# A chunked state-space scan worked one chunk ahead, with its decay exponentials built from broadcast cumulative sums

## The chip, the cores and the metric

The kernel runs on one core of one Trainium2 chip, in one launch. The metric is the device time of that launch in microseconds. The kernel before took 2804.77 us (median of three runs, 2800.13 to 2804.89).

## What is computed

The reference is one inference step of a two-layer decoder trunk: a Mamba-2 layer (the state-space scan of this case), then a layer of dilated sliding-window attention. 1024 prompt tokens and 8 sequences of 8 sample tokens go through it. The change touches only the scan. Cut to that:

```python
acum = jnp.cumsum(dt * A.reshape(g, r), axis=2)               # chunks of 128 tokens, 32 heads in 4 groups
seg = acum[:, :, :, None] - acum[:, :, None, :]
decay_ls = jnp.exp(jnp.where(causal, seg, -jnp.inf))
xdt = x * dt[..., None]
cb = jnp.einsum('bclgn,bcsgn->bclsg', C, B)
y_diag = jnp.einsum('bclsgr,bcsgrp->bclgrp', cb[..., None] * decay_ls, xdt)
decay_end = jnp.exp(acum[:, :, -1:] - acum)
states = jnp.einsum('bcsgn,bcsgrp->bcgrpn', B, xdt * decay_end[..., None])
# scan over the chunks: h = h * exp(acum[-1]) + states, h_in is the state ahead of a chunk
y_off = jnp.einsum('bclgn,cbgrpn->bclgrp', C, h_in) * jnp.exp(acum)[..., None]
y = y_diag + y_off + x * d_skip                                # then silu(z) gate and grouped RMSNorm
```

## The kernel before

Five programs run side by side, one for each engine (TensorE, VectorE, ScalarE, GpSimd, and SP, which only issues DMAs), each in the order in which it is written, and they meet at semaphores. `alone(eng)` is a semaphore increment on its own that carries the waits written ahead of it. All products are fp32 or, split in a high and a low part, three fp32r matmuls.

Ahead of the scan the step sizes dt and their products with A are made for all 32 heads (`dtv`, `dta`), and from these by matmuls against triangles the cumulative sums and their Exps (`ea`, `dec`, `dend`; L2096 to L2120, L1982 to L1992, L2238 to L2247).

Then a loop runs over 4 groups of 8 heads (`Fori` on every engine). In each group:
- the x, B and C columns are projected (L2256 to L2262, six blocks), convolved on VectorE (L2136 to L2158) and go through Silu into `xbc`; the weights come in on SP's queue and are split by ScalarE (`wxh`, L2000, L2033) and VectorE (`wxl`, L2126);
- nine chunks are scanned: eight of 128 prompt tokens (c = 0 to 7) and one of the 64 sample tokens (c = LC = 8).

In a chunk, TensorE does in this order: four transposes of x (L2299), a transpose of B (L2305), the product C.B (L2306), the product that turns `mix` into segment sums (L2312), the 24 matmuls of the gate z (L2273 to L2275; chunk 0's is done ahead of the scan), the transposes of y of the chunk before (`turn_y`, L2287), y_off from the state `hT` (L2364), y_diag (L2368, sixteen short matmul records for 8 heads) and the new state, here called y_state (L2374, into bank 7).

ScalarE copies x and B out of PSUM (`xt` L2046, `btok` L2052), makes the Exp of the segment sums in one pass of 1024 columns (L2055), Silu of z (L2059), copies the turned y (L2039), and makes the sum of squares of y (L2073). Exp and Silu lie in two function tables, so each chunk loads two.

VectorE makes `cbm` = C.B times the triangle (L2167), `xdt` (L2171), M = Exp times `cbm` over all heads (L2175, in place in `mix`), then the y chain: y_off times ea (L2194), plus y_diag (L2195), plus the skip product in `xt` (L2197), times `zs` (L2199); then the state (L2202, L2203), the mean (L2205) and, behind GpSimd's root, the normed y, called yn (L2207). Behind that comes the next chunk.

GpSimd does the skip product (L1942, in place in `xt`), `xdtd` = xdt times decay to the chunk's end (L1949), the product that feeds the next chunk's segment sums (`decay_sums`, L1929, 1024 columns) and the root (L1957).

`mix` has two buffers; `xt`, `btok`, `cbm`, `xdt`, `xdtd` have one. SP stores each turned y to DRAM (`store_y`, L1878), and loads and stores the sample states.

Of the kernel before, what the change touches and what calls it, by code (L numbers as in the profile page):

```python
# [31 lines left out]
D = 1024  # L32
# [13 lines left out]
CK = 4  # L46
# [84 lines left out]
def trunk_kernel(nc, a, o, s):  # L131

    outer = ExitStack()
    with outer:
# [92 lines left out]
        def con(name, rows=P):  # L227
# [25 lines left out]
        ea = sb("ea", [P, NT, NH])  # L253
        dend = sb("dend", [P, NT, NH])
# [3 lines left out]
        xt = sb("xt", [P, GW])  # L258
        btok = sb("btok", [P, DS])
        cbm = sb("cbm", [P, P])  # L260
# [9 lines left out]
        xdt = sb("xdt", [P, GW])  # L270
# [11 lines left out]
        sdec = sb("sdec", [P, XF, NSEQ])  # L282
        tiny = xbc[:, 3:5, :].rearrange("p a b -> p (a b)")[:, 0:5 * NT * NH].rearrange("p (a b) -> p a b", a=5)
        dtT = xbc[:, CF - 1, :]

        cw_rows = xdt[0:(CK + 1) * CONVF, 0:P]
# [24 lines left out]
            x_full xt_ready bc_full btok_ready cbm_ready sum_ready seg_full e_ready m_ready z_full z_ready  # L311
# [4 lines left out]
        q = {n: sem(n) for n in names.split()}  # L316
        wx_landed = [sem(f"wx_landed{i}") for i in range(2)]
# [642 lines left out]
        hp_landed = [sem(f"hp_landed{i}") for i in range(3)]  # L960
# [278 lines left out]
        def stage6_tensor(pe):  # L1239
# [594 lines left out]
        def _(sp):  # L1834
# [12 lines left out]
            sp.wait_ge(u_ready, NT)  # L1847
            with sp.Fori(0, NG) as g:
                for f in range(2, CF + 2):
# [31 lines left out]
                for c in range(LC):  # L1881
                    store_y(c)
# [29 lines left out]
        def _(pool):  # L1912
# [10 lines left out]
            def decay_sums(g, c, n):  # L1923

                r = ROWS[c]
                alone(pool)
                tri = con("tri" if c < LC else "tri8", r)[:, 0:r]
                out = mix[0:r, c % 2, 0:HG * r].rearrange("p (h l) -> p h l", h=HG)
                pool.tensor_tensor(out, over(tri, r, HG, r), bc(dta[0:r, c, bass.ds(g * HG, HG)], r, HG, r),  # L1929
                                   ALU.mult).then_inc(q["sum_ready"], 1)  # L1930

            with pool.Fori(0, NG) as g:
                for c in range(NT):
                    n = g * NT + c
                    r = ROWS[c]
                    if c == 0:
                        pool.wait_ge(q["yd_full"], n)
                        decay_sums(g, 0, n)
                    v = xt[0:r, :].rearrange("p (h d) -> p h d", h=HG)
                    pool.wait_ge(q["xdt_ready"], n + 1)  # L1940
                    alone(pool)
                    pool.tensor_tensor(v, v,  # L1942
                                       bc(vec[0:r, bass.ds(g * HG + 2 * NH, HG)], r, HG, HD), ALU.mult).then_inc(q["skip_ready"], 1)
                    if c:
                        pool.wait_ge(q["st_full"], g * LC + c)
                    else:
# [16 lines left out]
        def _(act):  # L1963
# [22 lines left out]
            act.activation(vec[:, NH:2 * NH], vec[:, NH:2 * NH], ACT.Exp).then_inc(q["acum_ready"], 1)  # L1986
            act.wait_ge(q["acum_full"], 2)
# [441 lines left out]
```

## Time and profile before

| | us |
|---|---|
| median of three runs | 2804.77 |
| lowest and highest | 2800.13, 2804.89 |
| the profiled execution | 2815.09 |
| its span in the trace | 2813.3 |
| TensorE busy in it | 2530.9 |
| VectorE busy | 1402.5 |
| ScalarE busy | 1044.5 |
| GpSimd busy | 397.6 |

All durations of the rows come from the profiled execution. Its span runs from the first to the last instruction; the 1.8 us between span and time lie around it. The four groups with their scans take up the stretch from 99 to about 1030 us of the span; the rest of the span is the second half of layer one and the attention layer, which the change doesn't touch. In a row of the timeline a matmul's end is modelled and matmuls overlap, so starts are compared with starts.

### The profile page before, as it was taken

What the parts mean: (1) busy time and instruction counts of PE and PEld (TensorE: products, weight loads), DVE (VectorE), ACT (ScalarE), POOL (GpSimd) and SP (SyncE); (2) the same over time, 40 slices, a digit from 0 to 9 for tenths busy, and PEclk for the clock granted to TensorE, in tenths of its full rate; (3) what the DMA queues carried; (4) which work ended last, traced back from release to release, by engine and by line L of the source; (5) the groups of instructions that cost most, each with busy time, mean ns of one, the idle gap of its engine ahead of it and who ended that gap; (6) DMA issues with size and microseconds to landing.
All of it is one profiled execution on the core that took longest, in us unless ns stands there. A gap on an engine that the chain in (4) does not pass through costs nothing.

```text
span 2813.3 us, 38754 instructions
## 1 busy us (share of the span) xinstructions
PE 2530.9 (90%) x12894; PEld 2064.7 (73%) x12894; DVE 1402.5 (50%) x3098; ACT 1044.5 (37%) x2179; POOL 397.6 (14%) x295
## 2 busy tenths in 40 slices
PE   4799799799989959999999999997998987778999
PEld 4777587596677737887788888886897876556776
DVE  3365455455545632333364577740666663237541
ACT  3244235224324521332332233331666774333221
POOL 0014004103202400000031233311000000001100
PEclk8899899899989979999999999998999998888999
DMA  3110220221121056322023322322233347444310
GB/s 105 57 42 24 84 66 21 61 72 38 43 81 46 23 182 177 83 82 100 31 95 118 125 107 73 108 77 79 64 84 84 87 103 223 127 136 151 132 56 20
DMA packets 215087, 243.59 MB, mean 87 GB/s; under 512 B 29831, under 2 KB 155647, under 8 KB 213912
## 3 DMA queue, kind: packets, MB, share of 16 engines
q1 hardware_dynamic: 214936, 241.60, 28.3%
q8 instruction: 92, 1.51, 0.2%
q14 instruction: 59, 0.48, 0.1%
HBM read 176.21 MB, written 69.14 MB: 87 GB/s over the span
## 4 chain that ended last, share of the span: by engine, by line
PE 64%; issue 17%; DVE 5%; DMA 5%; POOL 4%; SPq 3%; ACT 2%; POOLq 0%; DVEq 0%; ACTq 0%
PE bank L726 6%; PE bank L728 6%; PE bank L727 6%; PE bank L2259 4%; PE bank L2261 4%; PE bank L2260 3%; PE bank L1751 3%; PE bank L1733 3%; PE bank L651 2%; PE bank L653 2%; PE bank L652 2%; PE bank L1716 2%; POOL mix L1929 2%; POOL xdtd L1949 2%; PE bank L1826 1%
## 5 line engine op out<-in xcount | busy, mean ns | idle before, releaser
L726 PE MATMUL bank<-wh,uH 128*128 128x512 f32 x792 | 308.5, 389 | 0.0
L728 PE MATMUL bank<-wh,uL 128*128 128x512 f32 x792 | 308.1, 389 | 0.0
L727 PE MATMUL bank<-wl,uH 128*128 128x512 f32 x792 | 308.1, 389 | 0.0
L1548 ACT ACTIVATE sc<-sc,nmx 128x128 f32<-128x128 f32 (+1 forms) x384 | 169.7, 443 | 102.5 <-DVE nmx L1635 101.4
L2259 PE MATMUL bank<-uH,wxh 128*128 128x364 f32 (+1 forms) x576 | 193.2, 335 | 15.4 <-issue 10.5
L2261 PE MATMUL bank<-uH,wxl 128*128 128x364 f32 (+1 forms) x576 | 192.1, 333 | 6.0 <-issue 6.0
L2260 PE MATMUL bank<-uL,wxh 128*128 128x364 f32 (+1 forms) x576 | 192.6, 334 | 0.0
L728 PEld LDWEIGHTS bank<-wh,uL 128*128 128x128 f32 x792 | 148.6, 188 | 30.9
L727 PEld LDWEIGHTS bank<-wl,uH 128*128 128x128 f32 x792 | 148.7, 188 | 30.8
L726 PEld LDWEIGHTS bank<-wh,uH 128*128 128x128 f32 x792 | 148.7, 188 | 30.7
L1751 PE MATMUL bank<-kT,qT 128*128 128x128 f32 (+1 forms) x768 | 165.3, 340 | 1.3 <-ACT qT L1517 1.3
L1733 PE MATMUL bank<-vv,pT 128*128 128x64 f32 x1120 | 148.3, 268 | 0.1
L651 PE MATMUL bank<-woh,yh 128*128 128x512 f32 x288 | 114.4, 397 | 33.8 <-DVE wol L836 29.1
L1733 PEld LDWEIGHTS bank<-vv,pT 128*128 128x128 f32 x1120 | 141.9, 194 | 0.8 <-DVE pT L1615 0.3
L639 POOL TENSOR_TENSOR hs<-hs,mhalf 128x8 f32<-128x8 f32 (+1 forms) x54 | 108.5, 2009 | 237.0 <-DVE hs L888 237.0
L1631 DVE CUSTOM_DVE_ANT_0 sc<-bank,win 128x256 f32<-128x256 f32 (+1 forms) x256 | 87.8, 380 | 105.5 <-PE bank L1751 92.5
L2273 PE MATMUL bank<-wzh,uH 128*128 128x512 f32 x288 | 125.2, 435 | 6.2 <-ACT raw L2027 6.2
L1942 POOL TENSOR_TENSOR xt<-xt,vec 128x512 f32<-128x512 f32 (+1 forms) x36 | 67.3, 1869 | 431.2 <-DVE xdt L2171 431.2
L2259 PEld LDWEIGHTS bank<-uH,wxh 128*128 128x128 f32 x576 | 111.0, 193 | 22.6 <-issue 17.5
L1751 PEld LDWEIGHTS bank<-kT,qT 128*128 128x128 f32 x768 | 119.0, 198 | 6.6 <-ACT qT L1517 1.7
L652 PE MATMUL bank<-wol,yh 128*128 128x512 f32 x288 | 113.4, 394 | 0.0
L653 PE MATMUL bank<-woh,yl 128*128 128x512 f32 x288 | 113.3, 393 | 0.0
(330 smaller groups left out, 5534.7 us busy)
## 6 DMA issues: line engine op xcount, KB each, us to landing
yin<-scratch_yT SPq DMA_DIRECT2D x16, 1024.0 KB, 5.9
wr<-in_a_in_w SPq DMA_DIRECT2D x8, 2048.0 KB, 10.0
wx<-in_m_in_w SPq DMA_DIRECT2D x26, 512.0 KB, 3.9
scratch_q<-rot SPq DMA_DIRECT2D x48, 256.0 KB, 2.0
qn<-scratch_q SPq DMA_DIRECT2D x48, 256.0 KB, 3.5
scratch_u<-ub SPq DMA_DIRECT2D x48, 256.0 KB, 2.9
u<-scratch_u SPq DMA_DIRECT2D x24, 512.0 KB, 5.3
h<-in_x_prompt SPq DMA_DIRECT2D x2, 4096.0 KB, 19.6
```

Source lines behind the costliest of these rows:

```text
L651: pe.matmul(to, yh[:, v % 2, k, :], woh[j][:, k, :], start=(k == 0), stop=False)
L652: pe.matmul(to, yh[:, v % 2, k, :], wol[j][:, k, :], start=False, stop=False)
L653: last = pe.matmul(to, yl[:, v % 2, k, :], woh[j][:, k, :], start=False, stop=(k == DIT - 1))
L726: pe.matmul(bank[:, t % 3, :], high, whigh, start=(k == 0), stop=False)
L727: pe.matmul(bank[:, t % 3, :], high, wlow, start=False, stop=False)
L728: last = pe.matmul(bank[:, t % 3, :], low, whigh, start=False, stop=(k == KT - 1))
L1548: last = act.activation(v, v, ACT.Exp, bias=nmx[:, sl, head(j, x):head(j, x) + 1], accum_out=mxs[:, sl, AH + head(j, x):AH + head(j, x) + 1])
L1733: last = pe.matmul(bank[:, 4 + hd // 8, (hd % 8) * HD:(hd % 8 + 1) * HD], pT4[:, st0 % 2, (x * kind + k) * P:(x * kind + k + 1) * P], vv[: ...
L1751: pe.matmul(bank[:, 2 * (st0 % 2) + x, 0:n], qT[:, sl, j, x, :], kT[:, sl, j // REP, 2 - kind:2, :].rearrange("p a n -> p (a n)"), start=T ...
L2259: pe.matmul(to, wxh[:, f % 2, k, :], uH[:, k, c0:c1], start=(k == 0), stop=False)
L2260: pe.matmul(to, wxh[:, f % 2, k, :], uL1[:, k, c0:c1], start=False, stop=False)
L2261: last = pe.matmul(to, wxl[:, f % 2, k, :], uH[:, k, c0:c1], start=False, stop=(k == KT - 1))
```

## The change

- The two large matmuls per chunk that made the segment sums go, and so does GpSimd's product that fed them. Instead the negative cumulative sums are turned once (9 matmuls and three ScalarE copies ahead of the loop, `acT`), stored to a DRAM scratch `acum`, and SP loads for each chunk the rows of its 8 heads, broadcast to all partitions, into `mix` (512 KB for a full chunk). VectorE bounds them by the partition's own negative sum (`nacg`; a maximum in place of the causal mask), and ScalarE makes the Exp head by head, with that sum as its bias (8 Exps of 128 columns).
- `xt`, `btok`, `cbm` and `xdt` get two buffers. x, B, C.B (`turn_x`), the copies (`take_x`), `cbm`, `xdt` (`spread`), the bound (`bound_decay`) and the Exps (`decay`) of chunk c+1 are written into chunk c. Those of chunk 0 stand ahead of the loop over chunks.
- M moves from VectorE to GpSimd, behind `xdtd`, the skip product and the root of the chunk before.
- On TensorE the z product comes first in a chunk, then `turn_x` of the next, then the turned y.

The diff, cut to its core:

```diff
@@ SP
+            sp.wait_ge(q["turned_ready"], 5)
+            for g in range(NG):
+                sp.dma_start(s["acum"][g].rearrange("t h l -> h t l"),
+                             acT[g * HG:(g + 1) * HG, :].rearrange("h (t l) -> h t l", t=NT)).then_inc(q["cw_loaded"], 16)
+            sp.wait_ge(q["cw_loaded"], 48 + 16 * NG)
+            def load_decay(g, c):
+                r = ROWS[c]
+                src = s["acum"][bass.ds(g, 1), c, :, 0:r]
+                sp.dma_start(mix[0:r, c % 2, 0:HG * r].rearrange("p (h l) -> p h l", h=HG),
+                             src.broadcast_to([r, HG, r])).then_inc(decay_landed[c % 2], 16)
             with sp.Fori(0, NG) as g:
+                sp.wait_ge(q["yd_full"], g * NT)
+                load_decay(g, 0)
+                load_decay(g, 1)
...
                 for c in range(LC):
+                    if c + 2 < NT:
+                        sp.wait_ge(q["yd_full"], g * NT + c + 1)
+                        load_decay(g, c + 2)
                     store_y(c)
@@ GpSimd
                     pool.wait_ge(q["xdt_ready"], n + 1)
                     if c:
                         pool.wait_ge(q["st_full"], g * LC + c)
...
                     pool.tensor_tensor(xdtd[0:r, :] ...)
+                    pool.tensor_tensor(v, v, bc(vec[...]), ALU.mult).then_inc(q["skip_ready"], 1)
-                    if c + 1 < NT:
-                        decay_sums(g, c + 1, n + 1)
-                    pool.wait_ge(q["msy_ready"], n + 1)
-                    pool.tensor_tensor(ybuf[0:r, 2:3], ybuf[0:r, 1:2], mhalf[0:r, 0:1], ALU.pow).then_inc(q["ry_ready"], 1)
+                    if c:
+                        root(n - 1, P)
+                    pool.wait_ge(q["e_ready"], n + 1)
+                    pool.wait_ge(q["cbm_ready"], n + 1)
+                    alone(pool)
+                    pool.tensor_tensor(mv, mv, over(cbm[0:r, c % 2, 0:r], r, HG, r), ALU.mult).then_inc(q["m_ready"], 1)
+                root(g * NT + LC, ROWS[LC])
@@ ScalarE, ahead of the loop
+            act.wait_ge(q["acum_full"], 3)
+            for x in range(3):
+                w = min(4 * P, NT * P - 4 * P * x)
+                last = act.activation(acT[:, 4 * P * x:4 * P * x + w], bank[0:NH, 1 + x, 0:w], ACT.Copy, scale=-1.0)
+            last.then_inc(q["turned_ready"], 1)
@@ ScalarE, in a group
+                act.copy(nacg[:, :, :], nac[:, :, bass.ds(g * HG, HG)]).then_inc(q["cwg_ready"], 1)
...
+                def take_x(c, n):
+                    act.wait_ge(q["x_full"], n + 1)
+                    act.wait_ge(q["gated"], n - 1 if c else n)
+                    act.copy(xt[0:r, c % 2, :], bank[0:r, 2, :]).then_inc(q["xt_ready"], 1)
+                    act.wait_ge(q["bc_full"], n + 1)
...
+                    act.copy(btok[0:r, c % 2, :], bank[0:r, 1 + 2 * (c % 2), 0:DS]).then_inc(q["btok_ready"], 1)
+                def decay(c, n):
+                    act.wait_ge(q["sum_ready"], n + 1)
+                    for hh in range(HG):
+                        v = mix[0:r, c % 2, hh * r:(hh + 1) * r]
+                        last = act.activation(v, v, ACT.Exp, scale=-1.0, bias=nacg[0:r, c, hh:hh + 1])
+                    last.then_inc(q["e_ready"], 1)
+                decay(0, g * NT)
                 for c in range(NT):
+                    if c == 0:
+                        take_x(c, n)
+                    act.wait_ge(q["z_full"], n + 1)
                     act.wait_ge(q["gated"], n)
-                    act.wait_ge(q["seg_full"], n + 1)
-                        act.activation(mix[:, c % 2, :], bank[:, 2:4, :]..., ACT.Exp).then_inc(q["e_ready"], 1)
+                    alone(act)
                     act.activation(zs[0:r, :], bank[P - r:P, 4, :], ACT.Silu).then_inc(q["z_ready"], 1)
+                    if c + 1 < NT:
+                        take_x(c + 1, n + 1)
                     if c:
                         turn(c - 1, n - 1)
+                    if c + 1 < NT:
+                        decay(c + 1, n + 1)
@@ VectorE
+            chain(dve.memset(nac[:, :, :], 0.0))
+                dve.tensor_scalar(nac[0:r, :, :]..., bank[0:r, 5, c0:c1], -1.0, None, ALU.mult)
+            def bound_decay(g, c):
+                dve.wait_ge(decay_landed[c % 2], 16 * (5 - c % 2) * g + 16 * (c // 2 + 1))
+                dve.tensor_tensor(v, v, bc(nacg[0:r, c, :], r, HG, r), ALU.max).then_inc(q["sum_ready"], 1)
             low_x(0, 0)
+            dve.wait_ge(q["cw_loaded"], 48 + 16 * NG)
...
                 low_x(g + 1, 0)
+                bound_decay(g, 0)
+                def spread(c, m):
+                    dve.wait_ge(q["btok_ready"], m + 1)
+                    dve.tensor_tensor(cbm[0:r, c % 2, 0:r], bank[0:r, 1 + 2 * (c % 2), DS:DS + r], ...).then_inc(q["cbm_ready"], 1)
+                    dve.wait_ge(q["xt_ready"], m + 1)
+                    dve.tensor_tensor(hv(xdt[0:r, c % 2, :]), hv(xt[0:r, c % 2, :]), ...).then_inc(q["xdt_ready"], 1)
+                spread(0, g * NT)
                 for c in range(NT):
-                    dve.tensor_tensor(mv, mv, over(cbm[0:r, 0:r], r, HG, r), ALU.mult).then_inc(q["m_ready"], 1)
+                    if c + 1 < NT:
+                        bound_decay(g, c + 1)
+                        spread(c + 1, m + 1)
@@ TensorE
+            for t in range(NT):
+                m = con("tri") if t < PT else con("tri8", r)[:, 0:r]
+                last = pe.matmul(bank[0:NH, 1 + t // 4, t % 4 * P:t % 4 * P + r], dta[0:r, t, :], m, start=True, stop=True)
+            last.then_inc(q["acum_full"], 1)
             pe.wait_ge(q["acum_ready"], 5)
+            pe.wait_ge(q["turned_ready"], 5)
...
+                turn_x(0, g * NT)
                 for c in range(NT):
-                    (x transposes, B transpose, C.B)
-                    pe.wait_ge(q["sum_ready"], n + 1)
-                            last = pe.matmul(bank[:, 2 + half, :], con("after"), mix[:, c % 2, 512 * half:512 * (half + 1)], start=True, stop=True)
+                    if c:
+                        multiply_z(c, n)
+                    if c + 1 < NT:
+                        turn_x(c + 1, n + 1)
                     if c > 1:
                         pe.wait_ge(q["yT_ready"], n - 1)
                     if c:
-                        multiply_z(c, n)
-                    if c:
-                        pe.wait_ge(q["xt_ready"], n + 1)
                         turn_y(c - 1, n - 1)
                     pe.wait_ge(q["gated"], n)
                     pe.wait_ge(q["m_ready"], n + 1)
```

## Rows read from the trace of the kernel before

**Rows 1.** Stretches (us): length, then busy us per engine; granted clock; DMA

```profile
416.00:505.00 89.00, 86.90 (x433) 65.06 (x434) 50.00 (x79) 44.83 (x66) 42.45 (x31) 1.00 0.08 24
190.00:195.00 5.00, 5.00 (x15) 3.34 (x16) 3.90 (x6) 1.14 (x4) 0.00 (x0) 0.50 0.02 5
528.00:536.00 8.00, 6.77 (x37) 4.11 (x36) 3.22 (x6) 1.17 (x2) 0.00 (x0) 1.00 0.35 105
```

**Rows 2.** Timeline of a middle chunk, group 2, TensorE: start us, us, instruction

```profile
454.84 1.89 PE L2368 MATMUL bank<-xdt,mix 128*128 128x64 f32 x16
...
456.57 1.08 PE L2374 MATMUL bank<-xdtd,btok 128*128 128x512 f32 x2
...
458.26 1.88 PE L2312 MATMUL bank<-mix,cst 128*128 128x512 f32 x4
...
459.57 0.79 PE L2273 MATMUL bank<-wzh,uH 128*128 128x512 f32 x1
...
460.43 0.40 PE L2275 MATMUL bank<-wzh,uL 128*128 128x512 f32 x1
...
465.49 0.60 PE L2287 MATMUL bank<-cst,square 128*128 128x128 f32 x4
...
466.78 1.45 PE L2368 MATMUL bank<-xdt,mix 128*128 128x64 f32 x12
```

**Rows 3.** The same chunk's timeline, VectorE and GpSimd: idle before, and its releaser, bracketed

```profile
456.86 0.69 DVE L2194 TENSOR_TENSOR square<-bank,ea 128x512 f32<-128x512 f32 x1 [4.08 <-PE bank L2368]
...
458.31 0.69 DVE L2197 TENSOR_TENSOR square<-square,xt 128x512 f32<-128x512 f32 x1
...
459.03 0.69 DVE L2199 TENSOR_TENSOR square<-square,zs 128x512 f32<-128x512 f32 x1
...
460.97 0.14 DVE L2205 TENSOR_SCALAR ybuf<-ybuf 128x1 f32<-128x1 f32 x1
...
461.76 0.75 DVE L2207 SCALAR_TENSOR_TENSOR square<-square,ybuf,gain 128x512 f32<-128x512 f32 x1 [0.65 <-POOL ybuf L1957]
...
463.50 1.23 DVE L2175 TENSOR_TENSOR mix<-mix,cbm 128x1024 f32<-128x1024 f32 x1 [0.18 <-ACT mix L2055]
...
463.59 2.03 POOL L1942 TENSOR_TENSOR xt<-xt,vec 128x512 f32<-128x512 f32 x1 [1.86 <-DVE xdt L2171]
```

**Rows 4.** Timeline ahead of the loop: cumulative sums

```profile
86.33 3.97 PE L2245 MATMUL bank<-dta,cst 128*128 128x32 f32 x18 [12.35 <-DVE dta L2113]
...
94.24 0.38 ACT L1989 ACTIVATE ea<-bank 128x256 f32<-128x256 f32 x1 [13.38 <-PE bank L2245]
```

**Rows 5.** Groups by form, ScalarE (busy, mean ns); DMA issues (us to landing)

```profile
L1548 ACT ACTIVATE sc<-sc,nmx 128x128 f32<-128x128 f32 x208 | 81.7, 394 | 33.3 <-DVE nmx L1635 32.1
...
wx<-in_m_in_w SPq DMA_DIRECT2D x26, 512.0 KB, 3.9
...
gain<-in_m_norm_w SPq DMA_DIRECT2D x4, 256.0 KB, 10.2
```

**Rows 6.** Timeline at the first group's end: root done, next product

```profile
320.84 2.49 DVE L2207 SCALAR_TENSOR_TENSOR square<-square,ybuf,gain 64x512 f32<-64x512 f32 x1 [0.64 <-POOL ybuf L1957]
320.89 1.90 POOL L1929 TENSOR_TENSOR mix<-cst,dta 128x1024 f32<-128x1024 f32 x1
```

**Rows 7.** Timelines of chunks 0 and 1: group 1, then group 2

```profile
187.78 3.06 PE L2368 MATMUL bank<-xdt,mix 128*128 128x64 f32 x16
...
203.04 1.89 PE L2368 MATMUL bank<-xdt,mix 128*128 128x64 f32 x16
...
413.59 1.23 DVE L2126 TENSOR_TENSOR wxl<-wx,wxh 128x1024 fp32r<-128x1024 f32 x1 [2.11 <-ACT wxh L2033]
...
415.88 1.04 POOL L1942 TENSOR_TENSOR xt<-xt,vec 128x512 f32<-128x512 f32 x1 [93.09 <-DVE xdt L2171]
...
419.03 1.89 PE L2368 MATMUL bank<-xdt,mix 128*128 128x64 f32 x16
...
430.96 1.22 PE L2368 MATMUL bank<-xdt,mix 128*128 128x64 f32 x10
```

More of the change, by code:

```diff
@@ L253, in trunk_kernel @@
         ea = sb("ea", [P, NT, NH])
+        nac = sb("nac", [P, NT, NH])
+        nacg = sb("nacg", [P, NT, HG])
         dend = sb("dend", [P, NT, NH])
@@ L257, in trunk_kernel @@
         ones = sb("ones", [P, P])
-        xt = sb("xt", [P, GW])
-        btok = sb("btok", [P, DS])
-        cbm = sb("cbm", [P, P])
+        xt = sb("xt", [P, 2, GW])
+        btok = sb("btok", [P, 2, DS])
+        cbm = sb("cbm", [P, 2, P])
         same = ExitStack()
@@ L316, in trunk_kernel @@
         q = {n: sem(n) for n in names.split()}
+        decay_landed = [sem(f"decay_landed{i}") for i in range(2)]
         wx_landed = [sem(f"wx_landed{i}") for i in range(2)]
@@ L959, in trunk_kernel @@
         BEFORE5 = 16 * NT
-        hp_landed = [sem(f"hp_landed{i}") for i in range(3)]
+        hp_landed = wx_landed + decay_landed[0:1]
+        HP0 = (48 * NG + 16, 48 * NG + 16, 16 * 5 * NG)
         kept = st_landed
@@ L1921, in _, with root @@
             pool.wait_ge(q["vec_loaded"], 64)
[L1923 to L1930, printed above, removed]
             with pool.Fori(0, NG) as g:
+                def root(n, r):
+                    pool.wait_ge(q["msy_ready"], n + 1)
+                    pool.tensor_tensor(ybuf[0:r, 2:3], ybuf[0:r, 1:2], mhalf[0:r, 0:1], ALU.pow).then_inc(q["ry_ready"], 1)
                 for c in range(NT):
@@ L2159, in _ @@
                 low_x(g + 1, 0)
+                bound_decay(g, 0)
                 dve.wait_ge(q["nw_landed"], g * 16 + 16)
+                def spread(c, m):
+                    r = ROWS[c]
+                    hv = lambda t: t.rearrange("p (h d) -> p h d", h=HG)
+                    dve.wait_ge(q["btok_ready"], m + 1)
+                    dve.wait_ge(q["m_ready"], m - 1 if c else m)
+                    alone(dve)
+                    dve.tensor_tensor(cbm[0:r, c % 2, 0:r], bank[0:r, 1 + 2 * (c % 2), DS:DS + r], con("tri" if c < LC else "tri8", r)[:, 0:r], ALU.mult).then_inc(q["cbm_ready"], 1)
+                    dve.wait_ge(q["xt_ready"], m + 1)
+                    dve.wait_ge(q["yd_full"], m - 1 if c else m)
+                    dve.wait_ge(q["xdtd_ready"], m - 1 if c else m)
+                    dve.tensor_tensor(hv(xdt[0:r, c % 2, :]), hv(xt[0:r, c % 2, :]), bc(dtv[0:r, c, bass.ds(g * HG, HG)], r, HG, HD), ALU.mult).then_inc(q["xdt_ready"], 1)
+                spread(0, g * NT)
                 for c in range(NT):
@@ L2288, in turn_y, with turn_x @@
                     last.then_inc(q["yT_full"], 1)
+                def turn_x(c, n):
+                    r = ROWS[c]
+                    cs = cols(c)
+                    b = 1 + 2 * (c % 2)
+                    pe.wait_ge(q["xt_ready"], n)
+                    alone(pe)
+                    for f in range(XF):
+                        last = pe.transpose(bank[0:r, 2, f * P:(f + 1) * P], xbc[:, f, cs], ident)
+                    last.then_inc(q["x_full"], 1)
+                    if c > 1:
+                        pe.wait_ge(q["btok_ready"], n - 1)
+                        pe.wait_ge(q["cbm_ready"], n - 1)
+                    alone(pe)
+                    pe.transpose(bank[0:r, b, 0:DS], xbc[:, XF, cs], ident)
+                    pe.matmul(bank[0:r, b, DS:DS + r], xbc[:, XF, cs], xbc[:, XF + 1, cs], start=True, stop=True).then_inc(q["bc_full"], 1)
+                turn_x(0, g * NT)
                 for c in range(NT):
@@ L2373, in _ @@
                         pe.wait_ge(q["btok_ready"], n + 1)
-                        pe.matmul(bank[:, 7, :], btok[:, :], xdtd[:, :], start=True, stop=True).then_inc(q["st_full"], 1)
+                        pe.matmul(bank[:, 7, :], btok[:, c % 2, :], xdtd[:, :], start=True, stop=True).then_inc(q["st_full"], 1)
                 pe.wait_ge(q["h0_ready"], g * NSEQ + NSEQ)
```

92 lines of the change are left out of this document (32 added, 60 removed).

## The prediction

> **What bounds the kernel now.** I read the busy time by stage first, then the order of time of one middle chunk of the scan, then the places where an engine was held up. In the scan of the second group TensorE is busy 86.90 of 89 us at a granted clock of 1.00 [rows 1]; the same 24 matmul lines repeat without a hole, and from one y_diag to the next (L2368, 454.84 to 466.78) it is 11.94 us [rows 2]. Nothing else is late in that chunk: y_diag starts at 466.78, and M, the product that it needs, was made by VectorE at 463.50 to 464.73 [rows 3]. So a middle chunk is worth TensorE's own work. There are 9 chunks in each of 4 groups; the first has no z product beside it, and there TensorE waits; the last (the samples) is a different chain.
>
> **What the change takes from TensorE.** The product that makes the segment sums (L2312, two fp32 matmuls, four passes) goes. It starts 1.31 us before z, and z's first record is 0.79 long where a later one is 0.40, because it waits 0.4 behind the last pass [rows 2]. So it costs 1.71 to 1.72 us, 0.43 a pass. TensorE alone would then need 11.94 - 1.72 = 10.22 us per chunk. The transposes and B.C that move one chunk ahead only change place.
>
> **What it puts in its place.** VectorE loses M (1.23 us [rows 3]) and gets a maximum of the same shape: no difference. ScalarE gets eight Exps of 128 columns for one of 1024; between 0.19 (half of the 256-column Exp [rows 4]) and 0.39 (the mean of a 128-column Exp that also accumulates [rows 5]) each, 1.5 to 3.2 us; I take 2.4. It is busy half of the time (44.83 of 89 us [rows 1]) and the Exps are a chunk ahead: nothing in the middle, but on the path in chunk 0. GpSimd loses one product of 1024 columns (L1929) and gets M, of the same shape: 1.90 us [rows 6]. But what it lost could be made any time in a chunk, and M cannot: it now stands in GpSimd's queue behind xdtd, the skip product and the root of the chunk before, and y_diag waits for it. SP gets a 512 KB load per chunk, between 3.9 us (wx, as many bytes) and 10.2 (the broadcast gain, behind a larger load) [rows 5].
>
> **The new chain in a middle chunk.** Set T = end of y_diag of chunk c-1 (456.73 in this chunk [rows 2]). Without contention: VectorE's y times ea starts at T+0.13, y plus xt at 1.58, y times zs at 2.30, the mean at 4.24, and yn at 5.03 [rows 3].
>
> GpSimd's and VectorE's instructions hold each other up where both read two tensors of SBUF. At 463.50 VectorE started M, GpSimd started the skip product at 463.59, and that took 2.03 us [rows 3] where it takes 1.04 alone [rows 7]: it began when VectorE was 0.15 us from its end. At the end of a group GpSimd's L1929 starts 0.05 us after yn, straight behind the root, and still it is yn that waits: 2.49 us [rows 6] instead of 0.75 [rows 3]. The row is one of three: so it is at every group end where L1929 follows the root. After the change M follows the root in every chunk, so yn will wait in every chunk.
>
> The walk: y_state ends at T+0.92 [rows 2] and lets GpSimd start xdtd at T+1.07 (0.15 for the hop; 0 to 0.5 is possible). It holds VectorE until T+1.97, so y plus xt ends at 2.66 and not 2.27. The skip product, asked for at 2.1, comes between y plus xt and y times zs (VectorE waits for its own result there, and asks later): from 2.51 to 3.40. y times zs then ends at 4.09, which is 1.10 us late. From its start to the mean is 1.93 and from there to yn's start 0.79 [rows 3]: the mean at 5.33, the root's end at 6.1. M: 6.1 to 8.0. yn begins 1.7 us later than it could and ends at 8.55. TensorE turns y at 8.69 (0.14 on, the hop that y times ea shows behind y_diag); by its own work it would be there at 7.04; turn, y_off and y_diag's start take 1.29 [rows 2], y_diag 1.89: next T at T+11.87. That is 0.07 less than now: in the middle chunks the 1.72 us are given back whole. Chunks 2 to 7 of 4 groups: 24 x -0.07 = **-2 us** (with the hop's bounds -6 to +10).
>
> The Trainium skill (SBUF — State Buffer, Who interferes with whom) says that a VectorE instruction with at most one SBUF input does not contend with GpSimd. No row here overlaps the PSUM-fed L2195 with GpSimd, so no run here shows it; if that were otherwise, xdtd would begin 0.3 us later and the sum would be some 8 us higher.
>
> **Chunk 0.** Here nothing can be prepared beforehand and the new chain is longer. In group 2 VectorE ends wxl at 414.82 [rows 7]. Now: maximum 1.23 (to 416.1); eight Exps 2.4 (418.5); xt and btok copies, which ScalarE reaches only after these, 0.9 by the 0.38 of a 256-column pass [rows 4] (419.4); cbm 0.3 and xdt 0.69 (420.4); the next chunk's maximum is at VectorE first and holds xdtd 1.1 us (421.5); xdtd 0.9 (422.4); skip with the next xdt in between 1.5 (423.9); M 1.9 (425.7). y_off at 425.8. By then TensorE has idled some 10 us. Group 1 shows what follows: the granted clock was 0.50 in 190:195 [rows 1], the 1.2 GHz level, after TensorE had waited for M, and y_diag took 3.06 instead of 1.89 [rows 7]. So y_off, two passes of 0.43, takes 1.7, and y_diag starts at 427.5 instead of 419.03 [rows 7]: +8.5. With y_diag at 3.0 and y_state at half clock too, chunk 1's walk is the one above with a later xdtd, 12.3 from T to T; the second y_diag starts 3.0 + 12.3 - 1.9 = 13.4 after the first: 440.9 against 430.96, **+9.9 us**. In groups 1, 3 and 4 the kernel before has the half clock already: 187.78 to 203.04 is 15.26 [rows 7], so there it is 8.5 + 13.4 - 15.26 = **+6.6** each. Together **+29.8** (bounds 22 and 38: the Exps, the clock).
>
> **Smaller parts.** Before the loop: 9 more fp32 matmuls (18 passes at 0.22 [rows 4] = 4.0), then three ScalarE copies (two of 512 columns, one of 128; 1.3) ahead of the Exps that already end the wait there [rows 4], and 0.9 of added VectorE work (two passes of 288 columns, by 0.69 for 512 [rows 3]): **+6 us** (4 to 7; the first x product waits for all of it). The store of these rows to DRAM and its wait lie beside the first x product of the loop; uncovered it would be some 3 us once. The sample chunk: VectorE's work there begins some 0.7 us later behind the longer yn, and GpSimd no longer holds it; I take **0**. At group ends no L1929 follows the root, yn isn't held: 3 x -1.7 = **-5** (it is the last thing ahead of the next group's x products). The copy nac to nacg (0.2 us) is hidden by these products. Queues: SP issues the loads behind y_diag and ahead of the y store that waits longer, so no load of weights is moved; VectorE waits for the load ahead of the y chain, and has 8.4 us for it.
>
> **Sum.** -2 + 29.8 + 6 - 5 = +29. Against the profiled execution (2815.1, span 2813.3) 2844; that execution lies 10.3 above the median of 2804.8, so **2834** in the measure of the runs. All low ends together give +15 (2820), all high ends +50 (2855).
>
> **Rivals.**
> 1. *The lock costs little, TensorE stays the bound.* If GpSimd's two short products slip in beside the y chain and M beside yn, the root is at T+4.5, M ready at 6.9, and TensorE's 10.22 holds: -1.65 x 24 = -40, another -14 from chunks 0 and 1: 2780. The point: with a middle chunk under 10.9 us the fixed costs (+30 over 28 chunks) are paid, and the change is faster. Against it: the rows with 2.03 and 2.49; for it: TensorE has no other late input. Half of it gives 2807. Chance 0.23.
> 2. *yn goes ahead of M.* The tie is 0.05 us. Then M ends at 8.6, y_off follows it, T+11.45: 2834 - 0.42 x 28 = 2822. Against it: three of three. Chance 0.10.
> 3. *The decay load lands late.* It is asked for at T and VectorE's maximum stands ahead of the next y chain, so from 8.4 us of landing each further one lengthens every chunk; at 10.2, 1.8 x 28 = 50: 2884. For it: the only broadcast load took 10.2; against: that one stood behind a 2 MB load, and wx in runs of 512 bytes took 3.9 [rows 5]. Chance 0.12. A fall of the clock in the new 1.6 us idle of each chunk would go the same way; in 528:536 TensorE was busy 6.77 of 8 us, a like share, and the granted clock was 1.00 [rows 1].
> 4. *The new order does not take hold* (chunk 0's work not ahead, costs and gains small): within 0.2%. Chance 0.05.
>
> **How the numbers follow.** Forecast 0.50 (2820 to 2855), and the rivals as given. Rival 1 splits in 0.17 faster and 0.06 about equal. So faster by over 0.2% (about what a measurement of this kernel can tell from no change) 0.17, within it 0.11, slower 0.72. The range from 2787 to 2858 leaves out the full form of rival 1 and most of rival 3.
>
> **What would show it.** In the profile of the changed kernel: y_diag to y_diag 11.7 to 12.1 in the middle; yn at 2.4 us in all chunks, waiting behind M; y plus xt and y times zs held by 0.4 and 0.7; TensorE idle 1.6 us before the turn of y. In chunk 0 y_off some 11 us behind wxl. The first x product 6 us later. If yn takes 0.75 and the period is 10.2 to 10.9, rival 1 holds and the prediction is wrong; if VectorE's maximum waits for a DMA, rival 3.

## The result, and the profile after

The changed kernel takes 2868.57 us (median of 4 runs, 2861.92 to 2870.76) against 2804.83 (4 runs, 2800.13 to 2810.55): **2.1% slower**, ratio 1.0211 [1.0187, 1.0235], some 59 us. The forecast was 2834 (2787 to 2858): the sign is right, the size half, and the time lies 11 us beyond the range.

The two profiled executions differ less, 2861.92 against 2815.09, because the stages behind the scan, which the change leaves alone, were 13 us shorter in the one of after (over the profiled executions of all runs they take 1787 to 1802 us). In the scan itself, by the start times of y_diag (line 2434 after, 2368 before), the change costs 60 us:

| stretch of the scan | forecast, us | measured, us |
|---|---|---|
| start of the program to the first y_diag | +14.5 | +15.0 |
| first to second y_diag, 4 groups | -4.1 | +0.1 |
| second to eighth y_diag (chunks 2 to 7), 4 groups | -1.7 | **+26.4** |
| eighth y_diag to the samples, 4 groups | 0 | +2.7 |
| samples to the next group's first y_diag, 3 times | +20.4 | +15.8 |
| sum | +29 | +60 |

So the middle chunks hold nearly all of the error. First, three stretches of after by engine (length, busy us per engine, granted clock, DMA): the start of chunk 0, a middle chunk as it should be, and one of the long ones.

```profile
202.75:208.75 6.00, 6.00 (x23) 4.80 (x22) 2.25 (x4) 0.00 (x0) 0.41 (x1) 0.54 0.14 57
217.20:229.60 12.40, 10.51 (x57) 8.27 (x56) 10.05 (x12) 7.57 (x17) 5.35 (x4) 1.00 0.21 64
267.30:281.70 14.40, 13.18 (x56) 10.41 (x55) 9.95 (x12) 7.06 (x16) 5.42 (x4) 0.80 0.17 55
```

The good chunk takes 12.40 us at a clock of 1.00 (2.4 GHz), and TensorE is busy for 10.51 of them. The long chunk has the same work on every engine and a mean clock of 0.80. Of the 24 middle chunks (chunks 2 to 7 of four groups, from the start of one y_diag to the next) 10 take 12.39 to 12.46 us, and 14 take 12.54 to 14.47.

Second, VectorE's and GpSimd's timelines in a good chunk, whose T (end of y_diag) is 231.49; they answer [rows 3].

```profile
232.34 0.69 DVE L2257 TENSOR_TENSOR square<-square,bank 128x512 f32<-128x512 f32 x1
233.06 1.20 DVE L2259 TENSOR_TENSOR square<-square,xt 128x512 f32<-128x512 f32 x1
234.30 1.42 DVE L2261 TENSOR_TENSOR square<-square,zs 128x512 f32<-128x512 f32 x1
...
237.76 2.83 DVE L2269 SCALAR_TENSOR_TENSOR square<-square,ybuf,gain 128x512 f32<-128x512 f32 x1 [0.66 <-POOL ybuf L1952]
```

```profile
232.67 1.05 POOL L1963 TENSOR_TENSOR xdtd<-xdt,dend 128x512 f32<-128x512 f32 x1 [5.05 <-PE bank L2440]
233.67 1.49 POOL L1967 TENSOR_TENSOR xt<-xt,vec 128x512 f32<-128x512 f32 x1
237.18 0.55 POOL L1952 TENSOR_TENSOR ybuf<-ybuf,mhalf 128x1 f32<-128x1 f32 x1 [2.02 <-DVE ybuf L2267]
237.69 2.36 POOL L1975 TENSOR_TENSOR mix<-mix,cbm 128x1024 f32<-128x1024 f32 x1
```

These rows show the walk of the forecast: y plus xt is held by xdtd (1.20, not 0.69), the skip product (L1967) slips in front of y times zs and holds that (1.42), and M (L1975) starts 0.07 us ahead of yn, which then takes 2.83. One number is new: M takes 2.36, where the forecast had 1.90.

Third, TensorE in three chunks that follow each other: the turn of y (L2355) with TensorE's idle before it, y_off (L2430), y_diag (L2434) and y_state (L2440).

```profile
253.09 0.63 PE L2355 MATMUL bank<-cst,square 128*128 128x128 f32 x4 [1.99 <-issue]
253.56 1.02 PE L2430 MATMUL bank<-gain,xbc 128*128 128x512 f32 x2
254.42 1.90 PE L2434 MATMUL bank<-xdt,mix 128*128 128x64 f32 x16
...
265.51 0.63 PE L2355 MATMUL bank<-cst,square 128*128 128x128 f32 x4 [2.00 <-issue]
265.97 1.59 PE L2430 MATMUL bank<-gain,xbc 128*128 128x512 f32 x2
267.35 3.51 PE L2434 MATMUL bank<-xdt,mix 128*128 128x64 f32 x16
270.66 2.02 PE L2440 MATMUL bank<-xdtd,btok 128*128 128x512 f32 x2
...
280.42 0.63 PE L2355 MATMUL bank<-cst,square 128*128 128x128 f32 x4 [1.22 <-issue]
```

```profile
265.97:272.70 6.73, 6.73 (x23) 4.84 (x22) 3.00 (x6) 4.32 (x10) 0.00 (x0) 0.52 0.22 68
```

Ahead of the turn of y TensorE is idle for 1.9 to 2.0 us in 20 of the 24 chunks, and for 0.8 to 1.2 in four that follow a slow one. (`issue` means that the profile names no releaser; the turn starts 0.1 us behind the end of yn: 237.76 and 2.83 make 240.59, and that chunk's turn starts at 240.69.) Behind the idle from 263.5 to 265.5 the granted clock falls to half (1.2 GHz; the mean of the stretch in the last row is 0.52): y_off takes 1.59 and not 1.02, y_diag 3.51 and not 1.90, y_state 2.02 and not 1.08. These three stand on the chain from y_diag to y_diag, so the two chunks that this fall touches take 12.93 and 14.40 us and not 12.41 each, 2.5 us more. The chunk behind them has a shorter idle (1.22), since TensorE itself was late.

### The profile page after: what moved, and what is told of

Same layout as the page of the kernel before. It is cut to its first block, busy times and chain, and to the rows that moved or that the text cites. A ratio compares the mean times of both kernels' runs of the same rounds, so it can differ in the third digit from the quotient of the medians.

```text
span 2860.1 us, 39026 instructions
## 1 busy us (share of the span) xinstructions
PE 2509.6 (88%) x12776; PEld 2063.9 (72%) x12776; DVE 1496.8 (52%) x3101; ACT 1099.2 (38%) x2438; POOL 394.3 (14%) x295
## 4 chain that ended last, share of the span: by engine, by line
PE 74%; issue 11%; DVE 5%; DMA 4%; SPq 2%; ACT 2%; POOL 1%; DVEq 0%; POOLq 0%; ACTq 0%
PE bank L730 6%; PE bank L732 6%; PE bank L731 6%; PE bank L2327 4%; PE bank L2328 3%; PE bank L2329 3%; PE bank L1756 3%; PE bank L1738 3%; PE bank L2434 3%; PE bank L655 2%; PE bank L657 2%; PE bank L656 2%; PE bank L1721 2%; PE bank L2341 2%; PE bank L2343 2%
## 5 line engine op out<-in xcount | busy, mean ns | idle before, releaser
L2329 PE MATMUL bank<-uH,wxl 128*128 128x364 f32 (+1 forms) x576 | 192.8, 335 | 0.0
L2341 PE MATMUL bank<-wzh,uH 128*128 128x512 f32 x288 | 132.7, 461 | 6.1 <-ACT raw L2053 6.1
L1963 POOL TENSOR_TENSOR xdtd<-xdt,dend 128x512 f32<-128x512 f32 (+1 forms) x36 | 40.7, 1131 | 646.3 <-DVE xdt L2227 452.4
```

The lines of the kernel that those rows point to most:

```text
L2329: last = pe.matmul(to, wxl[:, f % 2, k, :], uH[:, k, c0:c1], start=False, stop=(k == KT - 1))
L2341: pe.matmul(bank[:, 4, :], uH[:, k, ts], wzh[:, k, :], start=(k == 0), stop=False)
```

## The experiments

The theory after this reading: (a) VectorE and GpSimd hold each other up where both read two tensors of SBUF (the texts below call it the lock), and that sets the middle chunk, as forecast, (b) M is 0.47 us longer than forecast, by the form of its operand, and (c) TensorE's new idle brings falls of its clock in some chunks. Each run undoes or adds one thing on the changed kernel; e6_all and e8_all_fill put several together. The table has them all; "chunk" is y_diag to y_diag in chunks 2 to 7 of all groups, and the ratio, with its 95% interval, is to the kernel before.

| run | edit | us (median) | ratio | chunk, us | idle of TensorE ahead of the turn of y |
|---|---|---|---|---|---|
| after | | 2868.6 | 1.0211 [1.0187, 1.0235] | 12.39 to 14.47 | 1.9 to 2.0; 0.8 to 1.2 behind a slow chunk |
| e1_fill | idle filled | 2846.1 | 1.0136 [1.0098, 1.0174] | 12.44 to 12.46 | 0.2 to 0.4 |
| e9_fill2 | idle filled by a quarter | 2853.2 | 1.0164 [1.0142, 1.0186] | 12.40 to 12.43 | 1.52 to 1.56; 1.2 to 1.3 in the last |
| e2_operand | M's other operand | 2839.9 | 1.0103 [1.0064, 1.0143] | 11.94 to 12.00 | 1.52 to 1.56 |
| e3_skip_first | skip product first | 2835.0 | 1.0095 [1.0057, 1.0132] | 11.69 to 11.74 | 1.25 to 1.31 |
| e7_yn_first | yn ahead of M | 2905.8 | 1.0340 [1.0318, 1.0363] | 13.25 to 15.37 | 0.6 to 2.9, behind the turn |
| e4_m_dve | M on VectorE | 2797.7 | 0.9958 [0.9941, 0.9976] | 11.18 to 11.29 | 0.5 to 0.7, behind the turn |
| e5_takex | copies ahead of the Exps | 2861.4 | 1.0181 [1.0145, 1.0217] | 12.40 to 14.48 | as after |
| e6_all | e3, e4, e5 together | 2772.1 | 0.9861 [0.9841, 0.9881] | 10.45 to 10.56 | none |
| e8_all_fill | e6, chunk 0 filled, and an earlier wait for the state | 2755.0 | 0.9820 [0.9803, 0.9836] | 10.32 to 10.41 | none |

### Is it the clock: TensorE's idle filled

```
+ def fill(times):
+     for i in range(times):
+         pe.matmul(bank[:, 7, :], uH[:, i % KT, 0:P], wzh[:, i % KT, :], start=True, stop=True)
  turn_x(0, g * NT)
+ fill(22)
  for c in range(NT):
      ...
          turn_x(c + 1, n + 1)
+     if c and c + 1 < NT:
+         pe.wait_ge(q["hT_ready"], g * LC + c)
+         alone(pe)
+         fill(7)
+     elif c == 0:
+         fill(24)
```

> The changed kernel with idle stretches of TensorE filled by matmuls whose result nobody reads (22 and 24 behind the first two turns of x in a group, 7 in each middle chunk ahead of the turn of y; 0.23 us each, so 1.6 us of the 1.9 us idle of a middle chunk). Theory (two causes): the lock of VectorE and GpSimd sets 12.41 us per middle chunk, and the chunks of 14.4 and 12.9 us come from falls of TensorE's clock after its idle. Then with the idle filled every middle chunk takes 12.4 (24 chunks, 15 us less in sum) and chunk 0 runs at the full clock (about 3 us less in each of 4 groups): 2868.6 - 27 = 2842. Rival (the lock alone): the long chunks come from VectorE, GpSimd or a DMA; they stay, and the time is that of the changed kernel, 2869, or more.

The wait for `hT_ready` (the state, made from y_state) comes with the fill, since these matmuls write bank 7, that of y_state. Measured 2846.1. Every middle chunk takes 12.44 to 12.46; the first of a group takes 12.5 and not 14.45. The windows (columns as above), the start of chunk 0 and the last middle chunk of group 1:

```profile
201.25:207.25 6.00, 6.00 (x34) 4.93 (x33) 3.87 (x4) 0.00 (x0) 2.50 (x2) 1.00 0.25 87
276.00:288.40 12.40, 12.22 (x63) 9.33 (x62) 10.04 (x12) 7.23 (x16) 5.39 (x4) 1.00 0.12 33
```

The clock is 1.00 in both, 0.54 and 0.80 in the stretches of after above. Adding work to TensorE takes 21 us off (1.0211 to 1.0136), of the 27 expected. So (c) holds, and the rival, that VectorE, GpSimd or a DMA makes the long chunks, falls. VectorE and GpSimd still give 12.45.

A smaller dose, and nothing in chunk 0 (the edit against e1_fill):

```
- fill(22) ... fill(24) ... fill(7)
+ fill(0)  ... fill(0)  ... fill(2)
```

> The changed kernel with only 2 matmuls whose result nobody reads in each middle chunk ahead of the turn of y (0.46 us of the 1.9 us idle), none in chunk 0. It leaves TensorE idle for some 1.4 us, as long as in the run whose M took 1.90, but with the order and the lengths of VectorE's and GpSimd's work unchanged. Theory (what brings the falls of the clock is how long TensorE is idle in each chunk): no chunk of 14.4 or 12.9 is left, all middle chunks take 12.4, chunk 0 stays at 14.4: 2868.6 - 15 = 2853. Rival (in the other runs the falls went for another reason, the shorter period or the changed work beside): the long chunks stay, 2865 to 2872.

Measured 2853.2, and all 24 middle chunks at 12.40 to 12.43; the first chunks of the groups stay at 13.3 to 14.7. One middle chunk, TensorE, then GpSimd and VectorE:

```profile
252.99 0.63 PE L2355 MATMUL bank<-cst,square 128*128 128x128 f32 x4 [1.53 <-issue]
```

```profile
249.98 2.36 POOL L1975 TENSOR_TENSOR mix<-mix,cbm 128x1024 f32<-128x1024 f32 x1
```

```profile
250.04 2.84 DVE L2269 SCALAR_TENSOR_TENSOR square<-square,ybuf,gain 128x512 f32<-128x512 f32 x1 [0.65 <-POOL ybuf L1952]
```

M and yn are as long as in after, and the chunk is as long; only TensorE's idle is 1.53 and not 2.0, and no clock falls in a middle chunk. So it isn't the other engines' work that decides over the falls. The run also has the earlier wait for the state, and none has that wait alone; but the idle of 2.0 us went down by just the 0.46 of the two matmuls. What lies between 1.56 and 1.9 us, and why one chunk of after falls and the next does not, no run here shows; the length of the one hole alone doesn't tell it.

### Is it the operand: M with an operand repeated along the row

```
- pool.tensor_tensor(mv, mv, over(cbm[0:r, c % 2, 0:r], r, HG, r), ALU.mult)
+ pool.tensor_tensor(mv, mv, bc(nacg[0:r, c, :], r, HG, r), ALU.mult)
```

> The changed kernel with another second operand of GpSimd's product M: one number for each head and row, repeated along the 128 columns, as in the product that GpSimd made before (L1929 of the kernel before), in the place of C.B, which is repeated over the heads. C.B is so left out of M. Theory A: the form of the operand is why M takes 2.37 us where the forecast took 1.90: M takes 1.9, a middle chunk 11.9, and with 0.47 in 28 chunks the time is 2868.6 - 13 = 2855 or lower, if the falls of the clock become fewer with the idle. Theory B: M is slow because it is a product of two data tensors in place, or because of the lock: M stays at 2.37 and the time at 2869.

Measured 2839.9. GpSimd, VectorE and TensorE in one middle chunk:

```profile
476.40 1.90 POOL L1975 TENSOR_TENSOR mix<-mix,nacg 128x1024 f32<-128x1024 f32 x1
```

```profile
476.47 2.37 DVE L2269 SCALAR_TENSOR_TENSOR square<-square,ybuf,gain 128x512 f32<-128x512 f32 x1 [0.66 <-POOL ybuf L1952]
```

```profile
478.94 0.63 PE L2355 MATMUL bank<-cst,square 128*128 128x128 f32 x4 [1.55 <-issue]
```

M takes 1.90, as L1929 did in [rows 6], yn ends that much earlier, and the chunk takes 11.96, where the forecast had 11.87. So (b) holds: what made M longer is the operand that runs along the row (128 different numbers for each head) where L1929 has one number per row and head. In place or not, and the lock, play no part in it: both are as they were. (The edit changes the operand's tile and values together with its form; but L1929, with other tiles in the same form, took 1.90 too.) The 0.45 saved per chunk is worth 11 us in the 24 middle chunks (13 were expected of all 28), and since the idle falls to 1.55, the falls of the clock in the middle chunks go as well, 15 us more: 26 us by the trace, 30 by the ratios.

### Is it the lock: the skip product first

```
+ (skip product, waiting for xdt_ready alone)
  if c:
      pool.wait_ge(q["st_full"], ...)
  (xdtd)
- (skip product)
```

> The changed kernel with GpSimd's skip product ahead of the wait for y_state and of xdtd: it needs xt alone, and so it is done before VectorE's y chain begins. Theory of the forecast (the lock holds y times zs by 0.7 us because the skip product runs in front of it): y times zs takes 0.7 and not 1.42, the whole chain behind it (mean, root, M, yn, turn of y) comes 0.7 us earlier, a middle chunk takes 11.7, and 28 chunks give 20 us: 2849. Rival: the length of 1.42 is not the lock's, or xdtd then is what holds the chain: less than 5 us.

Measured 2835.0; chunks 11.69 to 11.74, 0.7 less than 12.41, as the lock would have it. VectorE:

```profile
468.71 1.19 DVE L2260 TENSOR_TENSOR square<-square,xt 128x512 f32<-128x512 f32 x1
469.94 0.69 DVE L2262 TENSOR_TENSOR square<-square,zs 128x512 f32<-128x512 f32 x1
...
472.68 2.85 DVE L2270 SCALAR_TENSOR_TENSOR square<-square,ybuf,gain 128x512 f32<-128x512 f32 x1 [0.66 <-POOL ybuf L1952]
```

y times zs takes 0.69 when the skip product is out of its way; y plus xt is still held by xdtd and yn by M. The 33 us are more than the 20 expected, because the idle (1.30) brings no falls in the middle chunks.

### Who goes first: yn ahead of M

```
  pool.wait_ge(q["cbm_ready"], n + 1)
+ if c:
+     pool.wait_ge(q["yn_ready"], n)
  (M)
```

> The changed kernel with GpSimd waiting for yn of the chunk before, ahead of M: the order of the second rival of the prediction. Theory (yn and M hold each other up, and who starts first decides): yn takes 0.75 us and not 2.8, M follows it and ends some 0.85 us later than now, and y_off and y_diag wait for M and not for the turn of y: a middle chunk takes 12.1 to 12.2 and TensorE's idle is divided in two: 7 us less than the changed kernel, 2861, or 15 more off if the clock no longer falls. Rival (the 2.8 us of yn are its own or are spent waiting for something else): yn stays long, the chunk is as long or longer.

Measured 2905.8, 45 us more than expected and 37 more than after. VectorE and GpSimd:

```profile
469.71 0.75 DVE L2271 SCALAR_TENSOR_TENSOR square<-square,ybuf,gain 128x512 f32<-128x512 f32 x1 [0.66 <-POOL ybuf L1952]
470.38 1.22 DVE L2181 TENSOR_TENSOR mix<-mix,nacg 128x1024 f32<-128x1024 f32 x1
```

```profile
470.74 3.06 POOL L1977 TENSOR_TENSOR mix<-mix,cbm 128x1024 f32<-128x1024 f32 x1 [1.06 <-DVE square L2271]
```

yn takes its own 0.75, so its 2.8 was waiting. But VectorE goes straight on to the maximum (L2181), which also reads two tensors of SBUF, and M, asked for at 470.74, stands behind that: it takes 3.06 and not 2.36, and ends at 473.80. The first comer wins, and behind yn stands another VectorE instruction that comes first. TensorE is idle for up to 2.9 us and its clock falls in most chunks (15.37 at most). The two chunks whose granted clock is 1.00 throughout take 13.4, 1.0 more than the good chunks of after; by that, as an estimate, some 24 of the 37 us are the longer chain's, and the rest is the clock's.

### Out of the lock: M on VectorE

```
- (GpSimd: M)
+ (VectorE, behind yn of chunk c: weigh(c + 1, m + 1), the product M)
```

> The changed kernel with M given back to VectorE, behind yn of the chunk before; GpSimd keeps xdtd, the skip product and the root. Theory (M on GpSimd, locked against yn, is what gave back the gain): yn takes 0.75, M 1.23 behind it, beside TensorE's turn of y; a middle chunk takes 10.9 to 11.0, near TensorE's own 10.2, TensorE is idle some 0.7 us and its clock falls seldom: 28 x 1.45 = 41 us less than the changed kernel, 2827; with the falls of the clock gone another 15, 2812. Rival (the rest of the new chain is as long: the hold-ups by xdtd and the skip product): 12 us per chunk or more and 2855 to 2869.

Measured 2797.7, faster than before (0.9958 [0.9941, 0.9976]). VectorE:

```profile
469.87 0.75 DVE L2273 SCALAR_TENSOR_TENSOR square<-square,ybuf,gain 128x512 f32<-128x512 f32 x1 [0.65 <-POOL ybuf L1952]
470.54 1.22 DVE L2230 TENSOR_TENSOR mix<-mix,cbm 128x1024 f32<-128x1024 f32 x1
```

yn and M together take 1.9 us in the place of 2.8, and the turn of y starts behind yn, beside M. The chunk is 11.2, a little above the 10.9 to 11.0 expected: TensorE turns y at once, but y_off then waits 0.60 for M. So with M on VectorE the rest of the change (no segment sums on TensorE, everything a chunk ahead) does pay.

### Chunk 0: the copies ahead of the Exps

```
- decay(0, g * NT)
+ take_x(0, g * NT)
+ decay(0, g * NT)
  for c in range(NT):
-     if c == 0:
-         take_x(c, n)
```

> The changed kernel with ScalarE's copies of the first chunk's x and B (xt, btok) ahead of that chunk's eight Exps, in each group. Theory of the forecast (in chunk 0 everything stands in one row: maximum, Exps, copies, C.B, xdt, the next maximum, xdtd, skip, M): the copies run beside VectorE's maximum, C.B and xdt beside the Exps, so M waits for the Exps alone, and the first y_diag comes 3 to 4 us earlier in each of 4 groups: 14 us, 2855. Rival (GpSimd's row of xdtd, skip product and M ends as late, since it waits for VectorE's second maximum): less than 1.5 us per group, 2863 or more.

Measured 2861.4, 8 us less by the ratios (intervals overlap). The trace shows both parts: the first y_diag comes 3.7 us earlier in group 1 (199.06 against 202.75), and in the other groups, from the samples on, 2.7 to 5.5 earlier: 16 us in all, as expected. But in this run more of the middle chunks are long (their sum lies 22 us above 24 times 12.41, in after 15), which takes 7 back.

### All together

> M back on VectorE behind yn, the skip product first on GpSimd, and the copies of the first x and B ahead of the Exps: three edits of the changed kernel together. If the hold-ups add up as the single runs show them (11.2 us per middle chunk with M on VectorE, 0.7 less by the skip product), a middle chunk takes 10.5 us, near TensorE's own 10.2, and chunk 0 some 3.5 us less: 2797.7 - 20 - 14 = 2764, below both kernels. If TensorE's own work or VectorE's queue ends first instead, a middle chunk stays at 10.9 to 11.2: 2775 to 2785.

Measured 2772.1: 10.47 us in nearly all middle chunks, as the single runs added up, 1.4% below the kernel before. TensorE has no idle of over 0.1 us left in its rows there. With matmuls that nobody reads behind the second turn of x of a group besides, and, as in e1_fill and e9_fill2, the wait for the state ahead of the turn of y in the other chunks:

```
          turn_x(c + 1, n + 1)
+     if c and c + 1 < NT:
+         pe.wait_ge(q["hT_ready"], g * LC + c)
+         alone(pe)
+     elif c == 0:
+         fill(20)
```

> The kernel of the three edits (M back on VectorE, skip product first, copies ahead of the Exps) with 20 matmuls whose result nobody reads behind the second turn of x of each group: 4.6 us of the 5.0 us in which TensorE waits for the first M. Theory of the clock: y_off, y_diag and y_state of chunk 0 then run at the full clock, and from the first to the second y_diag it is 10.9 to 11.4 and not 13.9: 3 to 3.5 us in each of the groups where the clock falls, 2769 - 12 = 2757. Rival (chunk 0 is set by VectorE, GpSimd and ScalarE): the first two y_diags come when they come, less than 3 us in sum.

Measured 2755.0, 0.9820 [0.9803, 0.9836]: 50 us below the kernel before. The start of chunk 0 and a middle chunk:

```profile
196.20:202.20 6.00, 6.00 (x34) 4.89 (x33) 4.79 (x8) 4.13 (x11) 2.09 (x2) 1.00 0.27 90
247.90:258.30 10.40, 10.40 (x57) 8.25 (x56) 8.63 (x13) 7.52 (x18) 2.63 (x3) 1.00 0.23 76
```

TensorE is busy all the time: 10.35 is its own work, against the 10.22 that the forecast worked out from the kernel before. All first chunks take 10.36 too, where e6 had 13.7 to 14.0 in three groups. The middle chunks also became 0.12 shorter than in e6, 3 us in all, which was not expected. The trace shows where: y_off starts 0.14 to 0.18 us behind the last matmul of the turn of y, and 0.24 to 0.36 in e6. The earlier wait for the state is the only edit in these chunks; that it is the cause isn't shown, since no run has it alone.

## Why the prediction came out at half the size

**What TensorE gets rid of: right.** 10.22 forecast, 10.35 shown by e8_all_fill.

**The new chain in the middle chunk: right in mechanism, one term mis-sized.** y plus xt (held 0.5), y times zs (held 0.7), the mean, yn behind M, TensorE idle ahead of the turn of y: all as the walk had them, and e3_skip_first, e4_m_dve and e7_yn_first confirm the holds one by one. The failed term is M's price: "of the same shape: 1.90". L1929 has the same shape, but an operand repeated along the row; M's runs along it, and takes 2.36. 11.87 became 12.41; over 24 chunks 0.54 each make **13 us** of the error. M's 0.46 are 11 of these, and e2_operand puts the term back (11.96); the other 2 are small differences around it (xdtd, for one, starts 1.18 us behind T and not 1.07, and takes 1.05 and not 0.9). The forecast should have given M bounds, as it gave the Exps, since no row of before had a product with M's operands on GpSimd.

**The clock: the failed step.** This cost stood at nothing in the sum. The forecast put a fall of the clock in the new idle of each chunk beside rival 3 and dismissed it with one stretch of TensorE busy 6.77 of 8 us at a clock of 1.00 [rows 1]. A busy share says nothing of how the idle lies: in that stretch it lies in holes of some 0.9 us; in after TensorE is busy for 10.51 of 12.40, a like share, with one hole of 2.0 us in the chunk, and 14 of 24 chunks are longer than 12.5 us. Together they cost **15 us** (the sum of the 24 chunks less 24 times 12.41). The trace of before had nearer rows. In the sample chunk of each of its four groups a hole of 2.13 to 2.15 us (ahead of L2329) ends a stream at 1.00, and within 5 us behind it the clock is at 0.50; behind 1.53 to 1.56 us (ahead of z's first matmul, L2273) it stays at 1.00 in all four; and behind 2.71 to 2.72 us (ahead of chunk 0's y_off) it fell in three groups and not in group 2. The rows are of group 2 of the kernel before, the last ones by stretch:

```profile
405.76 0.47 PE L2273 MATMUL bank<-wzh,uH 128*128 128x512 f32 x1 [1.53 <-ACT raw L2027]
...
418.10 1.10 PE L2364 MATMUL bank<-gain,xbc 128*128 128x512 f32 x2 [2.71 <-DVE mix L2175]
...
515.50 1.44 PE L2329 MATMUL bank<-cst,u 64*128 64x8 f32 x8 [2.15 <-DVE u L2183]
...
532.88 0.66 PE L2342 MATMUL bank<-cst,raw 128*128 128x128 f32 x4 [0.86 <-DMA raw<-in_state_ssm]
```

```profile
418.10:423.00 4.90, 4.90 (x29) 3.65 (x30) 1.88 (x3) 0.36 (x1) 2.65 (x2) 1.00 0.03 5
508.00:513.30 5.30, 5.30 (x26) 4.20 (x24) 4.61 (x8) 4.38 (x8) 2.65 (x3) 1.00 0.00 0
516.50:520.00 3.50, 3.50 (x16) 2.92 (x16) 0.19 (x1) 0.59 (x1) 0.00 (x0) 0.50 0.00 0
```

So the forecast's 1.6 us lay beside rows without a fall, and the hole that came lay beside rows with one. The 0.46 by which M was under-priced made this worse: at the 1.52 to 1.56 of e2_operand, near the 1.6 of the forecast, no middle chunk falls. The two errors are one chain: M's price, the longer idle, the clock. They make 13 and 15 of the 31 us by which the scan lies above its forecast.

**Chunk 0: right in sum, for the group that was walked.** In group 2 the forecast had 12.7 us from the end of wxl to y_diag; measured 13.1:

```profile
433.20 1.23 DVE L2171 TENSOR_TENSOR wxl<-wx,wxh 128x1024 fp32r<-128x1024 f32 x1 [2.11 <-ACT wxh L2059]
...
439.73 1.23 DVE L2179 TENSOR_TENSOR mix<-mix,nacg 128x1024 f32<-128x1024 f32 x1
```

```profile
440.13 1.72 POOL L1963 TENSOR_TENSOR xdtd<-xdt,dend 128x512 f32<-128x512 f32 x1 [96.52 <-DVE xdt L2227]
441.82 1.49 POOL L1967 TENSOR_TENSOR xt<-xt,vec 128x512 f32<-128x512 f32 x1
443.27 2.34 POOL L1975 TENSOR_TENSOR mix<-mix,cbm 128x1024 f32<-128x1024 f32 x1
```

```profile
445.71 2.05 PE L2430 MATMUL bank<-gain,xbc 128*128 128x512 f32 x2 [5.33 <-POOL mix L1975]
447.55 3.52 PE L2434 MATMUL bank<-xdt,mix 128*128 128x64 f32 x16
```

Maximum, Exps and copies stand one behind the other, xdtd is held by the second maximum, and y_off runs at half clock. From the first to the second y_diag it is 14.45 and not 13.4 (+4 in four groups: M again, and y_diag at 3.5 where 3.0 was taken). The eight Exps took 2.44, the forecast 2.4.

**Prologue: right.** +6 forecast; the first x product starts at 105.00 and not at 99.12, +5.9, with 3.97 of new matmuls.

```profile
94.57 3.97 PE L2312 MATMUL bank<-cst,dta 128*32 128x128 f32 x18
```

**Group ends: right, a little more than forecast.** yn behind the samples is no longer held ([rows 6] had 2.49):

```profile
343.08 0.53 POOL L1952 TENSOR_TENSOR ybuf<-ybuf,mhalf 64x1 f32<-64x1 f32 x1 [37.03 <-DVE ybuf L2267]
```

```profile
343.65 0.74 DVE L2269 SCALAR_TENSOR_TENSOR square<-square,ybuf,gain 64x512 f32<-64x512 f32 x1 [0.64 <-POOL ybuf L1952]
```

From the samples to the next y_diag it is 1.5 us per group better than the forecast; in group 2 that lies between yn and wxl, in the x products, and no run took it apart. In the sum these -5 us and the +4 behind the first y_diags cancel, which is luck. The sample chunk (+2.7 in sum, forecast 0) ranges from 40.4 to 46.1 us over the groups of all these runs and tells nothing.

**The rivals.** Rival 1 (the lock costs little) fell: yn waits behind M in the middle of every group. Rival 2 (yn first) didn't come about, and its price was wrong too: 12 us less than the forecast was written, 37 more than after was measured, since the walk left out the maximum that stands behind yn on VectorE. Rival 3's load was no matter:

```profile
mix<-scratch_acum SPq DMA_DIRECT2D x32, 512.0 KB, 3.7
```

Its side remark was the case. What would have caught it is a rival of its own: a fall of the clock in some of the chunks, priced by the half-clock y_diag of [rows 7] (3.06 and not 1.89), with its own chance and a place in the range. Half of the chunks at 2 us each would have been 24 us on top; 15 came.

The Trainium skill (SBUF — State Buffer, Who interferes with whom) says that a VectorE instruction with at most one SBUF input, outside its two-port modes, does not contend with GpSimd; the trace of after agrees: y plus bank (L2257) took its 0.69 from 232.34 while xdtd ran from 232.67 with 1.05. The same section says that the order of issue decides who blocks; e7_yn_first agrees on both sides (yn 0.75, M 3.06).

## What to carry to other kernels

Price a moved instruction by a row with the same operands on the same engine, not by the same shape: with one operand repeated along the row the product took 1.90 us here, and 2.36 without. Where two engines lock each other out, an order that only a few hundredths of a microsecond decide must be walked through to what stands next in both queues. And where a chain takes the place of a bound on TensorE, look at how long each hole on TensorE is, not at its busy share: a fall behind one hole of 2.0 us cost 2.5 us here, and a few matmuls that nobody reads can be cheaper than the hole.

## What was not expected of the hardware

- GpSimd's 128x1024 product takes 1.90 us with one operand that has one number for each row and head, and 2.36 with two operands that run along the row.
- TensorE's granted clock fell to 0.50 behind holes of 1.9 to 2.0 us in a stream that was busy otherwise (14 chunks of 24 were longer for it), and in no middle chunk of the runs with holes of 1.56 us or less. A hole of 2.71 us in the kernel before passed without a fall.
- Filling these holes with work that is thrown away made the kernel 21 us faster; with 20 such matmuls per group in chunk 0, and the earlier wait for the state, the best kernel's median went from 2772.1 to 2755.0; 11.5 us of that lie between the first and the second y_diags, and 3 in the middle chunks.
